# Hybrid encoder layer: u stacked over phase pairs through memory, output bias on GpSimd

**Profile.** The page is one execution under the profiler, slowest core; times in us unless marked ns, Lnnn a source line. Parts: engine busy times, 40 slices in busy tenths (PEclk is TensorE's granted clock), DMA queues, the critical chain, the costliest instruction groups (busy, mean ns, idle before and its releaser), DMA issues. The chain is left out here.

```text
span 1148.2 us, 21064 instructions; the slowest of 8 cores (1136.4 to 1148.2 us)
## 1 busy us (share of the span) xinstructions
PE 973.5 (85%) x7940; PEld 523.7 (46%) x7940; DVE 525.3 (46%) x923; ACT 382.2 (33%) x570; POOL 300.2 (26%) x270
## 2 busy tenths in 40 slices
PE   1664799678898898877756999999999999999996
PEld 1242222244354454454442656544656544656543
DVE  7991334535566566573622223255213255213255
ACT  6485212134543654635423123121213121213120
POOL 1693200112504205104020010443010443011343
PEclk9877565768988989978868999999999999999999
DMA  9830320267326142330572999511976521966121
GB/s 241 191 95 3 92 37 1 36 130 131 74 80 143 40 136 72 111 85 1 164 154 65 242 244 219 93 74 57 211 142 106 92 74 57 201 99 104 20 74 74
DMA packets 45618, 122.36 MB, mean 107 GB/s; under 512 B 7056, under 2 KB 18576, under 8 KB 45520
## 3 DMA queue, kind: packets, MB, share of 16 engines
q0 software_dynamic: 16592, 45.91, 25.6%
q1 hardware_dynamic: 28928, 75.10, 20.5%
HBM read 142.84 MB, written 30.10 MB: 151 GB/s over the span
## 5 line engine op out<-in xcount | busy, mean ns | idle before, releaser
L1876 PE MATMUL BIG<-d_hT,d_wgu 128*128 128x256 bf16 (+1 forms) x1376 | 232.9, 328 | 6.5 <-DVE d_actT L1979 6.5
L1876 PEld LDWEIGHTS BIG<-d_hT,d_wgu 128*128 128x128 bf16 x1376 | 135.4, 98 | 97.0 <-issue 7.5
L1888 PE MATMUL d_down<-d_wdn,d_actT 128*128 128x512 bf16 x792 | 171.4, 379 | 0.0
L1979 DVE TENSOR_TENSOR d_actT<-BIG,d_sgq 128x512 bf16<-128x512 f32 (+1 forms) x88 | 49.0, 558 | 168.5 <-PE BIG L1876 156.4
L1888 PEld LDWEIGHTS d_down<-d_wdn,d_actT 128*128 128x128 bf16 x792 | 77.5, 98 | 92.8
L1876 PE MATMUL ACC<-d_hT,d_wgu 128*128 128x256 bf16 (+1 forms) x688 | 118.0, 325 | 0.5 <-DVE d_actT L1979 0.5
L534 PE MATMUL TP<-identb,xb 128*128 128x128 bf16 x416 | 40.3, 259 | 80.1 <-ACT xb L892 34.6
L2004 POOL DMA_DIRECT2D d_wgu<-w_gate_up x62 | 33.0, 533 | 255.1 <-PE BIG L1876 172.3
L1907 ACT ACTIVATE d_sgq<-BIG 128x512 bf16<-128x512 f32 (+1 forms) x88 | 43.0, 490 | 168.4 <-PE BIG L1876 160.7
L552 PE MATMUL ACC<-tT,w_inb 128*128 128x512 bf16 (+1 forms) x288 | 79.9, 436 | 21.8 <-ACT tT L921 7.7
L1876 PEld LDWEIGHTS ACC<-d_hT,d_wgu 128*128 128x128 bf16 x688 | 67.3, 98 | 44.8 <-issue 1.0
(11 more groups left out here) (213 smaller groups left out, 1372.4 us busy)
## 6 DMA issues: line engine op xcount, KB each, us to landing
d_wgu<-w_gate_up POOLq DMA_DIRECT2D x66, 512.0 KB, 7.4
z_sc<-xr SPq DMA_DIRECT2D x18, 512.0 KB, 5.1
d_r1q<-z_sc SPq DMA_DIRECT2D x18, 512.0 KB, 13.0
xt<-xprev SPq DMA_DIRECT2D x16, 512.0 KB, 9.1
xt<-xmain SPq DMA_DIRECT2D x16, 512.0 KB, 6.6
xr<-xmain SPq DMA_DIRECT2D x16, 512.0 KB, 12.6
y_main<-d_yo SPq DMA_DIRECT2D x16, 512.0 KB, 2.6
wdn_bf<-w_down POOLq DMA_DIRECT2D x11, 512.0 KB, 10.2
```

Of the source, the lines that this page charges most:

```text
L1876: ins = pe.matmul(gu_bank(u, g)[:, 0:cn], lhsT=wgu[b][:, kt, g * 128:(g + 1) * 128], rhs=hT[p % 2][:, kt, c0:c0 + cn], start=kt == 0, stop ...
L1888: ins = pe.matmul(dnb[h][:], lhsT=actT[:, j, n * 128:(n + 1) * 128], rhs=wdn[:, j, h * 512:(h + 1) * 512], start=j == 0, stop=j == NJ - 1)
L1979: dv.tensor_tensor(out=actT[:, j, c0:c0 + cn], in0=gu_bank(u, 1)[:, 0:cn], in1=sgq[u % 2][:, 0:cn], op=ALU.mult).then_inc(am, 1)
```

**Old kernel.**

| | before |
|---|---|
| time, median of 3 runs | 1146.97 us (1146.8 to 1155.53) |
| profiled execution, its own time | 1149.99 us |
| its span (slowest core, core 2) | 1148.2 us |
| spans of the eight cores | 1136.4 to 1148.2 us |
| mean granted TensorE clock of a core | 0.895 to 0.901 |
| TensorE busy | 973.5 us (85%) |
| VectorE (DVE) busy | 525.3 us (46%) |
| ScalarE (ACT) busy | 382.2 us (33%) |
| GpSimd (POOL) busy | 300.2 us (26%) |

**Task.**

```python
proj = x @ w_in                                   # q | k | v | u, u is 512 wide
a = window_attention(q, k, v)
bu = einsum('blgc,gpc->blgp', u, bb)              # 32 groups of 16 channels, 64 complex states each
h = associative_scan(h[l] = ab * h[l-1] + bu[l])  # over the positions l
y = Re(einsum('blgp,gcp->blgc', h, c)) + d_skip * u
s = glu(gelu(y))
h = layer_norm(ALPHA * x + concat(a, s) @ w_out)  # x is itself layer_norm(x_in, g, b)
y = layer_norm(ALPHA * h + swiglu(h))
```

**Change tried.**

- The projection of u writes its columns by phase: the moving operand `tT` is read with a step of 8 elements (16 bytes), and the output columns are phase first, chunk second.
- For each strip, `stack_u` writes u to memory in one transfer and reads it back in four, so that the four phase pairs of 32 channels lie above each other on the 128 partitions (`Vp` for strips 0 to 3, `Vo` for the others).
- `states` and `history` contract over all 128 partitions, with one matmul for even and one for odd phases, in place of eight over 32 partitions. `history` has 16 parts instead of 8, each over two strips, and they start inside the projection of strip 3.
- The convolution uses stacked tables (`Kst`) of 32 columns for each group, with tap tables made in eight banks instead of four.
- The output bias is no longer a matmul: GpSimd adds it to the residual rows. The expansions of C and B move from ScalarE to GpSimd and from GpSimd to VectorE.
- The skip term and `cat_ssm` follow the new order of columns.

```diff
+        zer = sb("zer", [64, 128], BF16)
+        ustB0 = sb("ustB0", [128, D], F32)
+        ust = ustB0[:].bitcast(BF16).rearrange("p (q c n) -> p q c n", q=4, c=4)
+        Vo = sb("Vo", [128, 4, 4, 2 * NC], BF16)
...
-        Kblk = sb("Kblk", [128, 4, 8, 128], BF16)
+        Kst = sb("Kst", [128, 16, 8, 32], BF16)
...
-            uprev = tb("uprev", [128, 4, NMAIN], BF16)
+            Vp = tb("Vp", [128, NPREV, 4, 4, 2 * NC], BF16)
...
+                return ((u2[s % 2][:] if is_out(s) else ust)[:, :, g[1], 0:W // 4],
+                        bank[:, 0:W].rearrange("p (q n) -> p q n", q=4))
...
+        def stacked(s):
+            return Vo[:] if is_out(s) else Vp[:, s]
+
+        def by_phase(ap):
+            return ap.rearrange("p (n r) -> p r n", r=T)
...
+                def stack_u(s):
+
+                    wait_acc_free(sp, ("proj", s, 3))
+                    if s > NPREV:
+                        sp.wait_ge(acc_mm, ACC_AT[("ssm", s - 1, 3)] + 1)
+                    src = u2[s % 2][:] if is_out(s) else ust
+                    sp.dma_start(out=dr["u"][s], in_=src.rearrange("p q c n -> p q (c n)")).then_inc(u_o, 16)
+                    sp.wait_ge(u_o, 16 * (s + 1))
+                    for q in range(4):
+                        sp.dma_start(out=stacked(s)[(3 - q) * 32:(4 - q) * 32].rearrange("p j c n -> p j (c n)"),
+                                     in_=dr["u"][s, :, q, :].rearrange("(j p) n -> p j n", p=32)).then_inc(v_in, 16)
...
-                                ins = pe.matmul(bank[:, 0:W], lhsT=w_inb[:, kt, c0:c0 + 128], rhs=tT[:, kt, 0:W],
+                                ins = pe.matmul(bank[:, 0:W].rearrange("p (r n) -> p r n", r=T),
+                                                lhsT=w_inb[:, kt, c0:c0 + 128], rhs=by_phase(tT[:, kt, 0:W]),
                                                 start=st, stop=sp_)
                             elif g[0] == "q":
...
                 def states(s, cts=range(4)):
                     nch = WID[s] // T
                     if cts[0] == 0:
-                        for n in range(4):
-                            wait_acc_free(pe, ("proj", s, n))
+                        pe.wait_ge(v_in, 64 * (s + 1))
                         if s > NPREV:
                             pe.wait_ge(at_ex, 2 * (row0(s) + TILES[s]))
                         else:
-                            pe.wait_ge(hh_fr, 8)
+                            pe.wait_ge(hh_fr, 16)
                     for ct in cts:
-                        uc = chunks(u2[s % 2][:, ct, 0:WID[s]])
                         for comp in range(2):
                             col = (ct * 2 + comp) * NC
-                            for r in range(T):
-                                for jj in range(4):
-                                    ins = pe.matmul(BIG[:, jj, col:col + nch],
-                                                    lhsT=Wst[jj * 32:(jj + 1) * 32, ct, T - 1 - r, comp, :],
-                                                    rhs=uc[jj * 32:(jj + 1) * 32, :, r], start=r == 0, stop=r == T - 1,
-                                                    tile_position=(jj * 32, 0), skip_group_check=True)
+                            for jj in range(4):
+                                for h in range(2):
+                                    ins = pe.matmul(BIG[:, jj, col:col + nch], lhsT=Wst[:, 4 * ct + jj, comp, 1 - h, :],
+                                                    rhs=stacked(s)[:, jj, ct, h * nch:(h + 1) * nch], start=h == 0, stop=h == 1,
+                                                    skip_group_check=True)
                         if ct == 3:
                             ins.then_inc(s_mm, 1)
 
                 def history(h):
 
-                    ct, pair = h // 2, h % 2
+                    ph, ct, pair = h // 8, h // 2 % 4, h % 2
                     if h == 0:
                         pe.wait_ge(tp_ev, TP_AT[("wst", 7)] + 1)
-                        for n in range(4):
-                            wait_acc_free(pe, ("proj", NPREV - 1, n))
+                    if h % 8 == 0:
+                        pe.wait_ge(v_in, 64 * (2 * ph + 2))
                     if h >= 2:
                         pe.wait_ge(hh_fr, h - 1)
-                    uc = chunks(uprev[:, ct, :])
                     for comp in range(2):
-                        col = comp * NPREV * NC
-                        for r in range(T):
-                            for jj in (2 * pair, 2 * pair + 1):
-                                ins = pe.matmul(BIG[:, jj, col:col + NPREV * NC],
-                                                lhsT=Wst[jj * 32:(jj + 1) * 32, ct, T - 1 - r, comp, :],
-                                                rhs=uc[jj * 32:(jj + 1) * 32, :, r], start=r == 0, stop=r == T - 1,
-                                                tile_position=(jj * 32, 0), skip_group_check=True)
+                        for jj in (2 * pair, 2 * pair + 1):
+                            for b in range(2):
+                                ins = pe.matmul(
+                                    BIG[:, jj, comp * 2 * NC:(comp + 1) * 2 * NC].rearrange("p (q n) -> p q n", q=2),
+                                    lhsT=Wst[:, 4 * ct + jj, comp, 1 - b, :], rhs=Vp[:, 2 * ph:2 * ph + 2, jj, ct, b * NC:(b + 1) * NC],
+                                    start=b == 0, stop=b == 1, skip_group_check=True)
                     ins.then_inc(hh_mm, 1)
...
-                        yv = chunks(bank[:, 0:W])
-                        uc = chunks(u2[s % 2][:, ct, 0:W])
-                        for l in range(1, T):
-                            pe.matmul(yv[:, :, l:T], lhsT=Kblk[:, ct, l, :], rhs=uc[:, :, 0:T - l], start=l == 1,
-                                      stop=False, skip_group_check=True)
+                        uv = stacked(s)
+                        for d in range(T):
+                            hs = 2 if d < T - 1 else 1
+                            for jj in range(4):
+                                pe.matmul(bank[jj * 32:(jj + 1) * 32, d * nch:(d + hs) * nch],
+                                          lhsT=Kst[:, 4 * ct + jj, d, :], rhs=uv[:, jj, ct, 0:hs * nch],
+                                          start=d == 0, stop=False,
+                                          tile_position=(0, jj * 32), skip_group_check=True)
                         if ct == 0 and s < SAMP:
                             pe.wait_ge(h_half, s - NPREV + 1)
                         if ct == (2 if s < SAMP else 0):
...
                         for r in range(T):
                             for comp in range(2):
                                 for jj in range(4):
-                                    j = 4 * ct + jj
-                                    pe.matmul(yv[jj * 32:(jj + 1) * 32, :, r], lhsT=Cmod[:, r + 1, j, comp, :],
-                                              rhs=Hb[:, j, comp, 0:nch], start=False, stop=False,
+                                    ins = pe.matmul(bank[jj * 32:(jj + 1) * 32, r * nch:(r + 1) * nch],
+                                              lhsT=Cmod[:, r + 1, 4 * ct + jj, comp, :],
+                                              rhs=Hb[:, 4 * ct + jj, comp, 0:nch], start=False, stop=r == T - 1 and comp == 1,
                                               tile_position=(0, jj * 32), skip_group_check=True)
-                        ins = pe.matmul(bank[:, 0:W], lhsT=Kblk[:, ct, 0, :], rhs=u2[s % 2][:, ct, 0:W], start=False,
-                                        stop=True,
-                                        skip_group_check=True)
                         ins.then_inc(acc_mm, 1)
...
-                        pe.wait_ge(g_b0, 6)
                     for h in range(2):
                         out = take_acc(("mix", s, m, h))[:]
                         for kt in range(KT):
-                            pe.matmul(out, lhsT=catT[:, kt, m * 128:(m + 1) * 128],
-                                      rhs=w_outb[:, kt, h * 512:(h + 1) * 512], start=kt == 0, stop=False)
-                        pe.matmul(out, lhsT=ones2[:], rhs=b0hl[:, h * 512:(h + 1) * 512], start=False,
-                                  stop=True).then_inc(acc_mm, 1)
+                            ins = pe.matmul(out, lhsT=catT[:, kt, m * 128:(m + 1) * 128],
+                                      rhs=w_outb[:, kt, h * 512:(h + 1) * 512], start=kt == 0, stop=kt == KT - 1)
+                        ins.then_inc(acc_mm, 1)
...
                 transposes("x", 3)
-                proj(3, range(6))
+                for n in range(4):
+                    proj(3, (n,))
+                    if n > 0:
+                        history(n - 1)
+                proj(3, (4, 5))
+                history(3)
                 transposes("x", 4, (0, 1))
-                history(0)
+                history(4)
                 transposes("x", 4, (2,))
-                history(1)
+                history(5)
                 transposes("x", 4, (3,))
-                for n in range(4):
```

(150 more changed lines are left out.)

72 lines of the change are left out of this document (23 added, 49 removed).

**Forecast.** TensorE was taken to set the pace where the change acts. 162 added - 45 under waits - 98 saved is plus 19 us, with some 6 perhaps given back: 1160 us, range 1080 to 1192 us.

**Effect.** The edit cost 7.4% of the run time.

The kernel became slower: 1233.51 us, the median of 4 runs (1232.19 to 1241.58), against 1151.25 us for the kernel before, the median of 4 runs (1146.8 to 1252.25). The ratio is 1.0743, with a 95% interval of 1.0662 to 1.0824. In some runs of any kernel, such as the one of 1252.25 us, the cores of a die are slower by some per cent at a lower granted clock; medians and ranges here include them, ratios and their intervals leave them out.

What follows compares the result with a forecast made beforehand.

Steps and rivals of the forecast that it cites:

- The price of the read: u projections, moving operand at 16-byte stride: 1.75 ns a column, 0.89 us against 0.30 us per 512 columns, adding about 162 us.
- The route to the other side: u projections: 1.75 ns belongs to 32-row tiles, not the stride; about 1070 us; faster by over 1% had chance 0.37.
- 45 us under waits: Of the projections' added 162 us, some 45 fall under TensorE waits of the first three strips and later strips' idle slots.
- 98 us of savings: TensorE: history sums, state sums, convolution and bias matmuls together save about 98 us.
- History: History sums on TensorE: 256 matmuls over 32 rows, 59.1 us, become 128 over 128 rows, 11 us: minus 48.
- the state sums: State sums on TensorE, 31.3 us and a little for the half strip, become a quarter of the instructions: minus 16.
- the convolution: Convolution on TensorE drops products with zero blocks: minus 20 us, an estimate.
- the bias: Bias matmuls on TensorE go: minus 13.9 us.
- the GpSimd adds: Adds on GpSimd should be hidden; no time given.
- the trip through memory: The trip of u through memory should be hidden; no time given.
- The 6 us: Whole kernel: faster evictions and a better clock may give back some 6 us.

**Why the prediction was wrong.**

**The main cause.** The projection of u reads its moving operand 16 bytes apart. Its 256 full matmuls take 234.4 us in place of 75.8, and with the half strip the projection has 169.6 us more. TensorE's other groups together gave back 86.3 us, and 83.3 us is what the span grew by. With that read put back in order and nothing else undone (ScalarE sorts the columns when it empties the bank), the kernel took 1100.6 us against 1158.82 us for the kernel before. The same read put alone into the kernel before raised it from 1158.82 to 1325.52 us.

**The price of the read: right.** The prediction took 1.75 ns a column from the history and state matmuls of before, which read u with the same step, and from the fact that the history took the same at two clocks. That gave 0.89 us a matmul and 162 us in all; measured were 0.90 us and 169.6 us. The route to the other side, that the 1.75 ns belonged to the tiles of 32 rows, is refuted: tiles of 128 rows pay it too. The Trainium skill, page "SBUF — State Buffer", section "Door 1: The DMA port swizzle", says that lines are 16 bytes and that crossing to a new one costs; step 8 agrees. Its "need ≥2 hits per line to absorb SRAM access latency" does not hold here for a step of 4 elements at full clock. In the kernel before with steps of 1, 2, 4 and 8 for the four column groups of u, 8 matmuls with two hits a line took 3.78 us at a granted clock of 1.00 and of 0.50, where the read of four hits a line took 1.97 us at 1.00. The measurement decides.

**The step that failed: 45 us under waits, beside savings counted whole.** The prediction let 45 us of the added time fall into TensorE's idle time, mainly the 34.6 us of waits for xb, the normalised tiles, and took off 98 us of savings in full. Four profiles show what became of this (those in the middle are of another chip, on which the kernel before was timed at 1158.82 us where the first had 1151.25):

| kernel | span | TensorE busy | TensorE idle | of it, waits for xb |
|---|---|---|---|---|
| before | 1148.2 us | 973.5 us | 174.7 us | 66.8 us |
| before, with the slow read alone | 1324.9 us | 1171.5 us | 153.4 us | 65.7 us |
| after, with that read in order | 1097.8 us | 866.8 us | 231.0 us | 60.6 us |
| after | 1231.5 us | 1056.8 us | 174.7 us | 60.3 us |

The waits for xb stand in the rows of the transpositions that read it, in the order of the table:

```profile
L534 PE MATMUL TP<-identb,xb 128*128 128x128 bf16 x416 | 40.3, 259 | 80.1 <-ACT xb L892 34.6 <-POOL xb L1620 32.2 <-ACT tT L921 8.2
...
L534 PE MATMUL TP<-identb,xb 128*128 128x128 bf16 x416 | 43.7, 274 | 76.8 <-ACT xb L894 33.7 <-POOL xb L1622 32.0 <-ACT tT L923 6.9
...
L560 PE MATMUL TP<-identb,xb 128*128 128x128 bf16 x416 | 37.7, 248 | 75.1 <-ACT xb L925 38.5 <-POOL xb L1650 22.1 <-ACT tT L954 8.9
...
L560 PE MATMUL TP<-identb,xb 128*128 128x128 bf16 x416 | 40.3, 260 | 73.9 <-ACT xb L926 38.2 <-POOL xb L1651 22.1 <-ACT tT L955 8.8
```

The waits in which the time was to hide did not shrink with the slow read, in either kernel. Of the 34.6 us, 22.4 came before the very first transposition, ahead of any projection. The others are not slack beside the projection but lie behind it in a chain: ScalarE normalises the rows of strip 2 only after it has evicted strip 1's projection and the turned cache, so the wait of 5.46 us ahead of strip 2 is 5.51 us after. A later projection moves such a wait; it does not fill it. One wait of 17.0 us, for the tiles of strip 4, is gone in the kernel after, but it is gone with the read in order too, and is still there with the slow read alone: other parts of the change removed it.

What the slow read did fill, 56.3 us, is idle time that the rest of the change had made. With the read in order TensorE waited 30.8 us for catT and 9.3 us for `ust`; after, 11.2 us and nothing. Seen from the other side, the rest of the change took 106.7 us off TensorE's busy time and only 50.4 us off the span. The prediction counted both, savings in full and 45 us hidden. On balance nothing was hidden: the idle time is 174.7 us before and after.

**The savings were sized at 98 us; TensorE got 86 us from all else.** History gave 46.4 us for a forecast of 48, the state sums 24.1 for 16, the convolution 16.9 for 20, the bias 13.9 for 13.9. Not in the sum were the tap tables, which grew by 9.4 us, and the gating matmuls, 18.5 to 25.9 us. Together with the projection's 8 us more this is 19 us of the miss. A good part of it comes with the slow read as well: with the read in order, TensorE's groups other than the projection are 106 us shorter than before, not 86, and the gating matmuls take 18.9 us; with the slow read alone in the kernel before they take 25.7 us. They ran at a granted clock of 1.00 before (371 to 381 us) and of 0.50 after (431 to 434 us). Why the clock was lower there is not shown.

**Left out: the order of catT.** The prediction called only the GpSimd adds and the trip through memory hidden and had no term for VectorE. The gated product is now scattered over catT, and VectorE's 20 operations take 54.8 us in place of 8.7. TensorE waited 11.2 us for them. Put in order, the kernel was faster by 9 us of span (some 18 us by the ratios to the kernel before), and by 25 us of span (16 by the ratios) where the projection was in order too. The 6 us that the prediction gave back for faster evictions and a better clock did not come: the evictions of u took 586 ns for 585, and the profiled core's mean granted clock was 0.891, and 0.895 before.

So 1160 missed 1233.5 us by 45 us of absorption, 19 us of sizes and 6 us of clock, and some 3 us that stay unexplained.

**The trip through memory: rightly called hidden, in this kernel.** The wait of 9.3 us for `ust` appears only once the projection is fast. For the GpSimd adds this is not shown, as no run takes them out: where GpSimd and VectorE both run, a scattered product takes 3.3 us against 2.4.

**What to carry to other kernels.**

Price a step in a moving operand by the bytes that the read passes, not by the elements it uses, and look for a matmul of the same kernel that already reads so: its duration against its number of columns, at two clocks, gives the price. If a tensor must be sorted, do it where an engine with slack touches it anyway; here ScalarE's eviction did it for nothing. Before counting idle time as a place where added work can hide, follow what the wait waits for: if the chain starts at the work that is made longer, the wait stays whole. And do not count a saving in full beside it: here 106.7 us less work on TensorE gave 50.4 us of span, and the idle time that was left is what the slow read then filled.

**What the hardware showed that was not expected.**

- The moving operand of a matmul passed 16 bytes of a partition in about 1.75 ns and never faster, at a granted clock of 1.00 as of 0.50: 512 bf16 columns took 0.90 us at a step of 8 elements, 0.45 us at a step of 4, and followed the clock at a step of 2 (0.23 us at 1.00).
- ScalarE evicted 512 columns from PSUM in 585 ns both in order and 32 bytes apart.
- VectorE's product of two bf16 tiles of 512 columns took 0.43 us with a plain output and 2.4 us with one written 16 bytes apart, 3.3 us while GpSimd computed; GpSimd's operation rose from 2.35 to 3.87 us in that time.
